# Attention over pairs of heads: packed K, V stationary, P normalised on DVE before the next maximum, transposes copied by ScalarE

## The chip, the cores and the metric

One core of one Trainium2 chip. The metric is the device time of one execution in microseconds. The kernel before takes 2364.95 us, the median of three runs (2364.1 to 2368.47).

## The reference, cut to what matters

The reference runs a small image model once: two mixers (a latent attention, then a gated linear attention), each behind a modulated norm, and then further mixers and two convolutional feed-forward blocks. The change touches the first mixer, over 768 tokens: 512 of the image (X) and 256 of the context.

```python
cq, ckv, kr, gate = split_last(h @ w_in, (384, 256, 32, 1024))
q = (rms_norm(cq, q_norm_g) @ w_uq).reshape(b, n, 16, 64 + 32)
kv = (rms_norm(ckv, kv_norm_g) @ w_ukv).reshape(b, n, 16, 64 + 64)
# image tokens: the 32 rotary columns of q and kr are rotated by position
k = concat([k_nope, broadcast(kr)], -1)
s = einsum('bqhrd,bkhd->bhrqk', q, k) * 96 ** -0.5
p = softmax(s); o = einsum('bhrqk,bkhe->bqhre', p, v)
out = (o.reshape(b, n, 1024) * silu(gate)) @ w_out
```

Image queries see all 768 keys, context queries the 256 context keys alone. All is float32; matrix products with weights are made as three products of rounded halves (high x high, low x high, high x low).

## The kernel before, in words

Activations lie with features on the partitions and the 768 tokens in the free dimension. The class `Plan` (L87) writes down in advance every PSUM tile, in TensorE's order: a key, the semaphore values that free it, and the weight tiles it takes. PSUM is four slots of 1024 columns (BANKS2, L29) and tile n uses slot n % 4; `tile` on TensorE (L404) waits until tile n - 4 has been read. Weights arrive in units of eight 128x128 tiles: SyncE loads a unit (L393), ScalarE rounds it to `whi` (`convert`, L775), POOL subtracts to get `wlo` (L1100), and TensorE waits for `wlo` at first use. ScalarE converts a unit when it comes to a tile in its own program from which the unit's first use is at most seven tiles (AHEAD) away, with three units in the air (CONV). Every engine runs its program in order, and ScalarE's and DVE's instructions each wait for the one before (`Serial`, L271).

The stage in question starts behind the input products. `kr` (L491) is made before the eight gate tiles, and DVE rotates it into rows 64 to 95 of K (L1222 to L1227). V is made for all heads (L502), copied by ScalarE, then follow the heads. A unit of work is one head h and one block q of 128 queries (UNITS, L67): 16 heads of six units, four with 768 keys and two with 256. For each unit u:

- `score` (L517), TensorE: Q block stationary, K moving, 96 rows, float32, in two records each.
- `row_max` (L1242), DVE: negated maximum over the keys.
- `softmax` (L871), ScalarE: exponential with the row sum accumulated, into `Pr`, two buffers.
- transposes of `Pr` (L558), TensorE, copied to `PT` by DVE (L1269).
- `out` (L531), TensorE: for each block of keys PT stationary and the head's 64 columns of V moving; DVE takes the reciprocal of the sum and scales the product into `O` (L1247), queries on the partitions.

The loop over u runs alike on each engine: the score, maximum and exponential of u + 2, then transposes of u, then output of u - 1. In between, once a head: the next head's Q and K (`qk`, L511; Q in 128 columns: 64 plain, 32 rotary, 32 swapped rotary; K in 64 of 128), copied by ScalarE (L865) and rotated by DVE from PSUM (`q_rope`, L1234), and one group `ada` (L456) of the conditioning product of later layers with its turn `ada_t` (L468). `ada` takes weights of 32 columns to four column groups of the array. Behind the last unit, O is transposed (L567, 48 transposes in eight tiles), multiplied by the gate on DVE (L1278), split into halves by ScalarE and DVE, and used as the moving operand of the output projection `l0` (L571).

## Time and profile before

| | us |
|---|---|
| median of the runs | 2364.95 |
| the profiled execution's own time | 2368.89 |
| its span, first to last instruction | 2367.1 |
| TensorE busy in the span | 2066.5 (87%) |
| DVE, ScalarE, POOL busy | 1143.4, 819.1, 689.7 |
| mean granted TensorE clock | 0.928 |

The profiled execution is one run on its own, 3.9 us above the median. Busy times are sums of the records of an engine; TensorE's matmuls are pipelined and their records overlap, so the rate of a group is read from the starts of its neighbours. PE is TensorE, ACT ScalarE, POOL GpSimd; a row's bracket says how long the engine was idle before it and what released it. PEclk is the granted clock, 1.00 being 2.4 GHz and 0.5 being 1.2 GHz.

### The profile page before, as it was taken

Reading aid. Unit: us, or ns where it says so; the run is one execution under the profiler, and the core shown is the slowest. Engines: PE = TensorE matmul, PEld = TensorE weight load, DVE = VectorE, ACT = ScalarE, POOL = GpSimd, SP = SyncE. Lnnn points to the kernel's source line nnn. Section 1 sums busy time; section 2 is a strip of 40 time slices with the busy share of each in tenths; the row PEclk is TensorE's granted clock in tenths of the full one; section 3 lists DMA queues with packets and bytes.
Section 4 is the critical chain, followed back from the end, with each engine's and each line's share of the span. In section 5 each row is a group of like instructions: output and inputs, shape, how many; then the busy total and the mean of one; then the engine's idle time right before and its main releaser. Section 6 shows DMA issues by size and latency. Waiting matters only on the chain.

```text
span 2367.1 us, 27756 instructions
## 1 busy us (share of the span) xinstructions
PE 2066.5 (87%) x10852; PEld 1683.4 (71%) x10852; DVE 1143.4 (48%) x1717; ACT 819.1 (35%) x1113; POOL 689.7 (29%) x304
## 2 busy tenths in 40 slices
PE   4899999999969789778484879999979997999997
PEld 3787878778858677667273658788758875878875
DVE  3331666666457577576699243313332524331332
ACT  3253232332233444543331243324332324332332
POOL 1121000000312232232135424444333542444442
PEclk9799999999979799889697989999989998999998
DMA  7111111111111101112120213332222321322321
GB/s 277 36 54 45 63 54 63 55 63 63 63 47 39 33 28 45 36 29 92 34 69 18 80 63 98 89 98 90 89 80 81 99 89 57 103 85 92 99 82 52
DMA packets 46545, 167.72 MB, mean 71 GB/s; under 512 B 5424, under 2 KB 5552, under 8 KB 46160
## 3 DMA queue, kind: packets, MB, share of 16 engines
q1 hardware_dynamic: 44496, 159.93, 21.1%
q10 hardware_dynamic: 1920, 6.02, 0.7%
q8 instruction: 87, 1.43, 0.2%
q14 instruction: 42, 0.34, 0.0%
HBM read 163.83 MB, written 2.10 MB: 70 GB/s over the span
## 4 chain that ended last, share of the span: by engine, by line
PE 72%; DVE 20%; ACT 5%; issue 2%; DMA 1%; ACTq 0%; POOL 0%; DVEq 0%
PE ps L430 19%; PE ps L431 19%; PE ps L432 19%; PE ps L527 4%; PE ps L537 3%; DVE ex L1116 2%; PE ps L558 2%; DVE hf L1116 2%; DVE acc L1116 2%; DVE sq L1116 2%; DVE Alo L1116 1%; DVE hf L1122 1%; ACT sq L792 1%; DVE tmp L1116 1%; PE ps L464 1%
## 5 line engine op out<-in xcount | busy, mean ns | idle before, releaser
L1100 POOL TENSOR_TENSOR wlo<-raw,whi 128x1024 fp32r<-128x1024 f32 x253 | 616.5, 2449 | 1550.2 <-ACT whi L775 1550.2
L430 PE MATMUL ps<-Ahi,whi 128*128 128x512 f32 (+1 forms) x1328 | 529.8, 399 | 43.9 <-issue 23.5
L431 PE MATMUL ps<-Alo,whi 128*128 128x512 f32 (+1 forms) x1328 | 522.8, 394 | 0.0
L432 PE MATMUL ps<-Ahi,wlo 128*128 128x512 f32 (+1 forms) x1328 | 517.0, 389 | 0.0
L775 ACT ACTIVATE whi<-raw 128x1024 fp32r<-128x1024 f32 x253 | 259.9, 1055 | 701.2 <-PE ps L432 680.2
L430 PEld LDWEIGHTS ps<-Ahi,whi 128*128 128x128 f32 x1328 | 257.6, 194 | 121.8 <-issue 38.9
L432 PEld LDWEIGHTS ps<-Ahi,wlo 128*128 128x128 f32 x1328 | 257.3, 194 | 54.1
L431 PEld LDWEIGHTS ps<-Alo,whi 128*128 128x128 f32 x1328 | 258.3, 194 | 47.8 <-issue 0.2
L1122 DVE SCALAR_TENSOR_TENSOR cv<-ps,vec,cv 128x511 f32<-128x511 f32 (+1 forms) x176 | 131.9, 750 | 320.6 <-ACT cv L792 315.9
L430 PE MATMUL ps<-Fhi,whi 128*128 128x512 f32 x416 | 167.3, 402 | 12.9 <-DVE Flo L1116 12.8
L431 PE MATMUL ps<-Flo,whi 128*128 128x512 f32 x416 | 165.5, 398 | 0.0
L1116 DVE TENSOR_TENSOR X<-ps,X 128x512 f32<-128x512 f32 x48 | 33.3, 693 | 270.9 <-PE ps L432 270.9
L432 PE MATMUL ps<-Fhi,wlo 128*128 128x512 f32 x416 | 164.0, 394 | 0.0
L792 ACT ACTIVATE Pr<-ps,small 128x768 f32<-128x768 f32 (+1 forms) x96 | 72.9, 760 | 197.3 <-DVE small L1245 119.2
L527 PE MATMUL ps<-K,Q 96*128 96x256 f32 (+1 forms) x320 | 119.4, 489 | 8.3 <-ACT Pr L792 4.8
L537 PE MATMUL ps<-V,PT 128*128 128x64 f32 x896 | 110.7, 269 | 0.3 <-DVE PT L1269 0.3
L537 PEld LDWEIGHTS ps<-V,PT 128*128 128x128 f32 x896 | 107.5, 192 | 0.4 <-issue 0.4
L430 PEld LDWEIGHTS ps<-Fhi,whi 128*128 128x128 f32 x416 | 79.0, 190 | 37.6 <-DVE Flo L1116 20.1
L1245 DVE TENSOR_REDUCE small<-ps 128x1 f32<-128x768 f32 (+1 forms) x96 | 74.9, 780 | 50.0 <-PE ps L527 46.2
L452 PE MATMUL ps<-acc,ones 128*128 128x512 f32 (+1 forms) x36 | 26.8, 860 | 80.5 <-DVE acc L1116 80.5
L430 PE MATMUL ps<-Hhi,whi 128*128 128x512 f32 x224 | 80.9, 361 | 14.6 <-issue 9.0
L432 PEld LDWEIGHTS ps<-Fhi,wlo 128*128 128x128 f32 x416 | 79.3, 191 | 18.2
(231 smaller groups left out, 3227.3 us busy)
## 6 DMA issues: line engine op xcount, KB each, us to landing
raw<-in_units SPq DMA_DIRECT2D x301, 512.0 KB, 3.6
X<-in_xT ACTq DMA_DIRECT2D x1, 2048.0 KB, 12.8
out_xT<-X SPq DMA_DIRECT2D x8, 256.0 KB, 2.0
CX<-in_ctxT ACTq DMA_DIRECT2D x1, 1024.0 KB, 15.1
masks<-in_masks ACTq DMA_DIRECT2D x1, 512.0 KB, 3.5
gmw<-in_gmw ACTq DMA_DIRECT2D x1, 384.0 KB, 2.8
bs<-in_bs ACTq DMA_DIRECT2D x1, 384.0 KB, 3.8
vec<-in_vec ACTq DMA_DIRECT2D x1, 312.5 KB, 4.5
```

Of the source, the lines that this page charges most:

```text
L430: nc.tensor.matmul(out, sh, mh, start=first, stop=False)
L431: nc.tensor.matmul(out, sh, ml, start=False, stop=False)
L432: return nc.tensor.matmul(out, sl, mh, start=False, stop=last)
L527: last = nc.tensor.matmul(ps[:, o0:o0 + c1 - c0], Q[0:96, h % 2, q * P:(q + 1) * P], K[0:96, h % 2, c0:c1], start=True, stop=True)
L537: last = nc.tensor.matmul(ps[:, 0:HV], PT[:, u % 2, i * P:(i + 1) * P], V[:, t, h * HV:(h + 1) * HV], start=i == 0, stop=i == len(keys) - 1)
L558: last = nc.tensor.transpose(ps[:, i * P:(i + 1) * P], Pr[:, u % 2, i * P:(i + 1) * P], ident[:, :])
L775: nc.scalar.activation(whi[:, s % CONV, :], raw[:, c % RAW, :], ACT.Copy).then_inc(sem("whi"), 1)
L792: do(nc.scalar.activation(out, in_, f, scale=scale, **kw), sem_name)
L1100: nc.gpsimd.tensor_tensor(wlo[:, s % CONV, :], raw[:, plan.unit_at[("split", s)] % RAW, :], whi[:, s % CONV, :].bitcast(fp32), ALU.subtrac ...
L1116: do(TTi(out, x, y, op), s)
L1122: do(STTi(out, x, sc, y, op0, op1), s)
L1245: do(nc.vector.tensor_reduce(small[:, 0, u % 8:u % 8 + 1], ps[:, 0:n], AX.X, MAX, negate=True), "mx")
```

## The change

- Heads go in pairs: a unit is (head 2p + i, block q), and the two heads of a pair alternate. The loop over u keeps score, maximum and exponential two units ahead. `Pr` has three buffers.
- K of both heads of a pair comes from one product of 128 columns (64 each), and ScalarE copies each half to its head's K. The first head of a pair has its plain rows at 0 to 63 and rotary rows at 64 to 95; the second has rotary rows at 32 to 63, plain rows at 64 to 127, and rows 0 to 31 of its K cleared once by POOL. Q of a head is copied whole by ScalarE, and DVE rotates it from SBUF in three operations.
- DVE takes the reciprocal of unit u + 1's sum and scales its `Pr` (`inverse`), and only then takes the maximum of u + 2. ScalarE copies the transposes of both heads.
- The output product has V's 64 columns stationary and PT moving. The first head's goes to partitions 0 to 63, the second's to 64 to 127 of one tile, for both heads at once, with features on the partitions as the projection wants them. DVE multiplies it by the gate in place, in `gate0`. The transposes of O and their tiles are gone.
- When a pair is complete, ScalarE makes its high half (`pair_high`, in the second step of the next pair) and POOL its low half (`pair_low`). POOL's program takes the clearing of K and these low halves ahead of the weight unit that ScalarE converts after the scores named in `before_split`.
- PSUM slots in attention are assigned: scores 0 and 1 by u % 2; the output and the second head's transposes 2; the first head's transposes, Q, K, `ada` and `ada_t` 3. Elsewhere the four rotate.
- `kr` is made behind the gate tiles and goes to both layouts of K on DVE behind the norm of ckv; Q of heads 0 and 1 and K of pair 0 are made before V. The weights uq, uk and win0 are laid out to match.

```diff
-UNITS = [(h, q) for h in range(H) for q in range(TN)]
+PAIRS = H // 2
+UNITS = [(2 * p + i, q) for p in range(PAIRS) for q in range(TN) for i in range(2)]
...
+            slot = (slots or range(BANKS2))[self.turn % len(slots or range(BANKS2))]
+            self.turn += 1
+            self.slot.append(slot)
+            self.before.append(self.in_slot.get(slot))
+            self.in_slot[slot] = n
...
+        def queries0(h, slots=None):
+            tile(("Q", h), [("q_raw", h + 1)], [("uq", k, h) for k in range(3)], slots=slots)
+        def keys0(p, slots=None):
+            tile(("K", p), [("k_nope", 2 * p + 2)], [("uk", k, p) for k in range(2)], slots=slots)
...
         def score(u):
-            tile(("S", u), [("p", u + 1)])
+            tile(("S", u), [("p", u + 1)], slots=[u % 2])
+        def out(p, q):
+            tile(("O", p, q), [("og", TN * p + q + 1)], slots=[2])
...
+            tile(("PT", u), [(("pta", "ptb")[i], u // 2 + 1)], slots=[3 - i])
+            if i:
+                if q < 2 and p + 1 < PAIRS:
+                    queries0(2 * p + 2 + q, [3])
+                if q == 2 and p + 1 < PAIRS:
+                    keys0(p + 1, [3])
+                if q in (2, 4):
+                    ada(*more[2 * p + (q - 2) // 2], slots=[3])
+                if q in (3, 5):
+                    ada_t(*more[2 * p + (q - 3) // 2], slots=[3])
...
-        V, O = place(8704, "V", [TN, D]), place(14848, "O", [TN, D])
+        V, Ohi = place(8704, "V", [TN, D]), place(14848, "Ohi", [KD, N], fp22)
+        Olo = place(2560, "Olo", [KD, N], fp22)
...
+        Q, K = (place(28672 + 3072 * i, n, [2, 2, N]) for i, n in enumerate(["Q", "K"]))
+        Pr, PT, arow = sq, hf, rstd
...
             def score(u):
                 h, q = UNITS[u]
+                p, i = divmod(h, 2)
                 ps = tile(("S", u))
...
+                    pe.wait_ge(sem("kz"), 1)
+                rows = slice(0, 128 if i else 96)
                 for c0, c1 in (BOTH if q < TX else [(T, N)]):
                     o0 = c0 if q < TX else 0
-                    last = nc.tensor.matmul(ps[:, o0:o0 + c1 - c0], Q[0:96, h % 2, q * P:(q + 1) * P],
-                                            K[0:96, h % 2, c0:c1], start=True, stop=True)
+                    last = nc.tensor.matmul(ps[:, o0:o0 + c1 - c0], Q[rows, p % 2, i, q * P:(q + 1) * P],
+                                            K[rows, p % 2, i, c0:c1], start=True, stop=True)
                 done(last)
-            def out(u):
-                h, q = UNITS[u]
-                ps = tile(("O", u))
-                pe.wait_ge(sem("pt"), u + 1)
+            def out(p, q):
+                ps = tile(("O", p, q))
+                pe.wait_ge(sem("pta"), TN * p + q + 1)
+                pe.wait_ge(sem("ptb"), TN * p + q + 1)
                 keys = unit_keys(q)
-                for i, t in enumerate(keys):
-                    last = nc.tensor.matmul(ps[:, 0:HV], PT[:, u % 2, i * P:(i + 1) * P],
-                                            V[:, t, h * HV:(h + 1) * HV], start=i == 0, stop=i == len(keys) - 1)
+                for n, t in enumerate(keys):
+                    for i in range(2):
+                        h = 2 * p + i
+                        last = nc.tensor.matmul(ps[64 * i:64 * i + 64, 0:P], V[:, t, h * HV:(h + 1) * HV],
+                                                PT[:, i, n * P:(n + 1) * P], start=n == 0, stop=n == len(keys) - 1)
                 done(last)
...
+                p, q, i = u // (2 * TN), u // 2 % TN, u % 2
                 if u + 2 < NU:
                     score(u + 2)
+                if i == 0 and u:
+                    out(*divmod(u // 2 - 1, TN))
                 ps = tile(("PT", u))
-                pe.wait_ge(sem("p"), u + 1)
-                for i in range(len(unit_keys(UNITS[u][1]))):
-                    last = nc.tensor.transpose(ps[:, i * P:(i + 1) * P], Pr[:, u % 2, i * P:(i + 1) * P], ident[:, :])
+                pe.wait_ge(sem("pn"), u + 1)
+                for n in range(len(unit_keys(q))):
+                    last = nc.tensor.transpose(ps[:, n * P:(n + 1) * P], Pr[:, u % 3, n * P:(n + 1) * P], ident[:, :])
                 done(last)
-                if u:
-                    out(u - 1)
-            out(NU - 1)
+                if i:
+                    if q < 2 and p + 1 < PAIRS:
+                        queries0(2 * p + 2 + q)
+                    if q == 2 and p + 1 < PAIRS:
+                        keys0(p + 1)
+                    if q in (2, 4):
+                        ada(*more[2 * p + (q - 2) // 2])
+                    if q in (3, 5):
+                        ada_t(*more[2 * p + (q - 3) // 2])
+            out(PAIRS - 1, TN - 1)
             for m in range(8):
-                ps = tile(("OT", m))
-                pe.wait_ge(sem("o"), NU)
-                for t in range(TN):
-                    last = nc.tensor.transpose(ps[:, t * P:(t + 1) * P], O[:, t, m * P:(m + 1) * P], ident[:, :])
+                ps = tile(("l0", m))
+                for k in range(KD):
+                    pe.wait_ge(sem("ol"), k + 1)
+                    w = tuple(weights(("l0", m), k))
+                    for c0, c1 in BOTH:
+                        last = product(ps[:, c0:c1], w, (Ohi[:, k, c0:c1], Olo[:, k, c0:c1]), k == 0, k == KD - 1)
                 done(last)
-            for m in range(8):
-                tile(("l0", m))
-                done(linear(("l0", m), Ahi, Alo, 0, SAT["attn"] + 1, BOTH))
...
+            def queries0(h):
+                ps = psum(("Q", h))
+                act(Q[:, h // 2 % 2, h % 2, :], ps[:, 0:N], ACT.Copy, sem_name="q_raw")
+            def keys0(p):
+                ps = psum(("K", p))
+                for i, r in enumerate([slice(0, 64), slice(64, 128)]):
+                    act(K[r, p % 2, i, :], ps[r, 0:N], ACT.Copy, None, sc, "k_nope")
...
             def softmax(u):
                 n = P * len(unit_keys(UNITS[u][1]))
                 ps = psum(("S", u))
-                if u >= 2:
-                    ac.wait_ge(sem("psum"), plan.index[("PT", u - 2)] + 1)
+                if u >= 3:
+                    ac.wait_ge(sem("psum"), plan.index[("PT", u - 3)] + 1)
                 ac.wait_ge(sem("mx"), u + 1)
-                act(Pr[:, u % 2, 0:n], ps[:, 0:n], ACT.Exp, small[:, 0, u % 8:u % 8 + 1], 1.0, "p",
+                act(Pr[:, u % 3, 0:n], ps[:, 0:n], ACT.Exp, small[:, 0, u % 8:u % 8 + 1], 1.0, "p",
                     small[:, 1, u % 8:u % 8 + 1])
-            qk(0)
+            def pair_high(p):
+                ac.wait_ge(sem("og"), TN * p + TN)
+                act(Ohi[:, p, :], gate0[:, p, :], ACT.Copy, sem_name="oh")
             softmax(0)
             softmax(1)
             for u in range(NU):
-                if u % TN == 1 and u // TN + 1 < H:
-                    qk(u // TN + 1)
+                p, q, i = u // (2 * TN), u // 2 % TN, u % 2
                 if u + 2 < NU:
                     softmax(u + 2)
-            for m in range(8):
-                psum(("OT", m))
-                high(Ahi[:, m, :])
+                n = P * len(unit_keys(q))
+                ps = psum(("PT", u))
+                act(PT[:, i, 0:n], ps[:, 0:n], ACT.Copy, sem_name=("pta", "ptb")[i])
+                if i:
+                    if q < 2 and p + 1 < PAIRS:
+                        queries0(2 * p + 2 + q)
+                    if q == 2 and p + 1 < PAIRS:
+                        keys0(p + 1)
+                    if q == 1 and p:
+                        pair_high(p - 1)
+            pair_high(PAIRS - 1)
...
+            def pair_low(p):
+                po.wait_ge(sem("oh"), p + 1)
+                nc.gpsimd.tensor_tensor(Olo[:, p, :], gate0[:, p, :], Ohi[:, p, :].bitcast(fp32),
+                                        ALU.subtract).then_inc(sem("ol"), 1)
+            def before_split(n):
+                while attended[0] < NU and plan.index[("S", attended[0])] <= n:
+                    u = attended[0]
+                    if u == 0:
+                        po.wait_ge(sem("lo"), SAT["ckv"] + 2)
+                        nc.gpsimd.memset(K[0:32, :, 1, :], 0.0).then_inc(sem("kz"), 1)
+                    if u // (2 * TN) and u % (2 * TN) == 5:
+                        pair_low(u // (2 * TN) - 1)
+                    attended[0] += 1
+                    if attended[0] == NU:
+                        pair_low(PAIRS - 1)
+            attended = [0]
...
             def q_rope(h):
-                ps = psum(("Q", h))
-                ve.wait_ge(sem("q_nope"), h + 1)
-                tt(Q[r, h % 2, 0:T], ps[r, 0:T], rope[r, :], MUL, "q_rope")
-                tt(acc[r, 0:T], ps[r2, 0:T], rope[r2, :], MUL, "q_rope")
-                tt(Q[r, h % 2, 0:T], Q[r, h % 2, 0:T], acc[r, 0:T], ADD, "q_rope")
-                do(nc.vector.tensor_copy(Q[r, h % 2, T:N], ps[r, T:N]), "q_rope")
+                ve.wait_ge(sem("q_raw"), h + 1)
+                r, r2 = ROWS[h % 2]
+                q = Q[:, h // 2 % 2, h % 2, :]
+                tt(acc[r, 0:T], q[r2, 0:T], rope[r2, :], MUL, "q_rope")
+                tt(q[r, 0:T], q[r, 0:T], rope[r, :], MUL, "q_rope")
+                tt(q[r, 0:T], q[r, 0:T], acc[r, 0:T], ADD, "q_rope")
...
-            def out(u):
-                h, q = UNITS[u]
+            def inverse(u):
                 ve.wait_ge(sem("p"), u + 1)
+                n = P * len(unit_keys(UNITS[u][1]))
                 do(nc.vector.reciprocal(small[:, 2, u % 8:u % 8 + 1], small[:, 1, u % 8:u % 8 + 1]))
-                ps = psum(("O", u))
-                ts(O[:, q, h * HV:(h + 1) * HV], ps[:, 0:HV], small[:, 2, u % 8:u % 8 + 1], None, MUL, s="o")
+                ts(Pr[:, u % 3, 0:n], Pr[:, u % 3, 0:n], small[:, 2, u % 8:u % 8 + 1], None, MUL, s="pn")
+            def out(p, q):
+                ps = psum(("O", p, q))
+                g = gate0[:, p, q * P:(q + 1) * P]
+                ve.wait_ge(sem("gate0"), p + 1)
+                tt(g, ps[:, 0:P], g, MUL, "og")
...
+            q_rope(1)
             row_max(0)
             row_max(1)
+            inverse(0)
             for u in range(NU):
-                if u % TN == 1 and u // TN + 1 < H:
-                    q_rope(u // TN + 1)
-                if u % TN == 5:
-                    ada_t(*more[u // TN])
+                p, q, i = u // (2 * TN), u // 2 % TN, u % 2
+                if u + 1 < NU:
+                    inverse(u + 1)
                 if u + 2 < NU:
                     row_max(u + 2)
-                n = P * len(unit_keys(UNITS[u][1]))
-                ps = psum(("PT", u))
-                do(nc.vector.tensor_copy(PT[:, u % 2, 0:n], ps[:, 0:n]), "pt")
-                if u:
-                    out(u - 1)
-            out(NU - 1)
+                if i == 0:
+                    if u:
+                        out(*divmod(u // 2 - 1, TN))
+                if i:
+                    if q < 2 and p + 1 < PAIRS:
+                        q_rope(2 * p + 2 + q)
+                    if q in (2, 4):
+                        ada(*more[2 * p + (q - 2) // 2])
+                    if q in (3, 5):
+                        ada_t(*more[2 * p + (q - 3) // 2])
+            out(PAIRS - 1, TN - 1)
             scales(1)
-            for m in range(8):
-                ps = psum(("OT", m))
-                b = to_split(N)
-                ve.wait_ge(sem("gate0"), m + 1)
-                tt(b, ps[:, 0:N], gate0[:, m, :], MUL, "hf")
-                queued(Ahi[:, m, :], Alo[:, m, :])
-            flush()
```

## Rows read from the trace of the kernel before

**Rows 1.** The page, parts 1, 4 and 5: busy time; the last chain; a group

```profile
PE 2066.5 (87%) x10852; PEld 1683.4 (71%) x10852; DVE 1143.4 (48%) x1717; ACT 819.1 (35%) x1113; POOL 689.7 (29%) x304
...
PE 72%; DVE 20%; ACT 5%; issue 2%; DMA 1%; ACTq 0%; POOL 0%; DVEq 0%
...
L775 ACT ACTIVATE whi<-raw 128x1024 fp32r<-128x1024 f32 x253 | 259.9, 1055 | 701.2 <-PE ps L432 680.2
```

**Rows 2.** Stages: us; PE, PEld, DVE, ACT, POOL busy (x); PEclk; DMA share; GB/s

```profile
196.50:223.73 27.23, 22.57 (x106) 18.08 (x104) 4.28 (x4) 11.97 (x12) 4.72 (x2) 1.00 0.06 21
318.48:341.83 23.35, 22.76 (x170) 18.67 (x170) 15.12 (x31) 6.73 (x15) 0.00 (x0) 1.00 0.13 46
224.00:590.00 366.00, 356.81 (x2663) 291.77 (x2662) 236.79 (x466) 113.98 (x230) 18.98 (x8) 1.00 0.17 58
590.00:605.04 15.04, 10.81 (x77) 9.88 (x76) 11.61 (x21) 6.56 (x7) 4.96 (x2) 0.86 0.17 65
...
770.00:1170.00 400.00, 303.70 (x1577) 252.48 (x1577) 271.56 (x440) 173.81 (x233) 106.72 (x54) 0.83 0.13 42
```

**Rows 3.** Timeline, PE, within one head: start us, us, instruction, [idle before <-releaser]

```profile
318.48 1.56 PE L527 MATMUL ps<-K,Q 96*128 96x512 f32 x4 [0.32 <-ACT Pr L792]
...
323.34 0.48 PE L430 MATMUL ps<-Chi,whi 128*128 128x512 f32 x1
...
328.69 1.46 PE L527 MATMUL ps<-K,Q 96*128 96x512 f32 x4
329.98 0.82 PE L558 MATMUL ps<-ident,Pr 128*128 128x128 f32 x6
330.63 1.45 PE L537 MATMUL ps<-V,PT 128*128 128x64 f32 x12
...
333.23 1.45 PE L537 MATMUL ps<-V,PT 128*128 128x64 f32 x12
334.61 1.08 PE L464 MATMUL ps<-raw,cnd 128*32 128x128 f32 x32
335.62 0.70 PE L527 MATMUL ps<-K,Q 96*128 96x256 f32 x2
```

**Rows 4.** Timeline, DVE, the same head

```profile
320.14 0.96 DVE L1245 TENSOR_REDUCE small<-ps 128x1 f32<-128x768 f32 x1 [1.65 <-PE ps L527]
...
321.60 0.16 DVE L1250 RECIPROCAL small<-small 128x1 f32<-128x1 f32 x1
321.80 0.28 DVE L1119 TENSOR_SCALAR O<-ps,small 128x64 f32<-128x64 f32 x1
...
327.77 0.69 DVE L1116 TENSOR_TENSOR Q<-ps,rope 32x512 f32<-32x512 f32 x1 [3.05 <-ACT Q L792]
...
335.83 0.42 DVE L1196 COPY hf<-ps 128x256 f32<-128x256 f32 x1 [0.75 <-PE ps L464]
```

**Rows 5.** Timeline, ACT, the same head

```profile
321.22 0.90 ACT L792 ACTIVATE Pr<-ps,small 128x768 f32<-128x768 f32 x1 [2.79 <-DVE small L1245]
322.02 0.19 ACT L792 ACTIVATION_READ_ACCUMULATOR Pr<-ps,small 128x1 f32 x1
...
326.84 0.81 ACT L792 ACTIVATE Q<-ps 64x768 f32<-64x768 f32 x1 [2.53 <-PE ps L432]
```

**Rows 6.** Source line 1119 in the late mixer: ns min/median/max

```profile
L1119 DVE TENSOR_SCALAR mV<-mV,mst x4: 620/2564/2611, 1228.8 to 1236.6; 128x768 f32<-128x768 f32 x4
```

**Rows 7.** Timeline, POOL, over the instructions of Rows 6

```profile
1227.97 8.23 POOL L1100 TENSOR_TENSOR wlo<-raw,whi 128x1024 fp32r<-128x1024 f32 x3 [15.09 <-ACT whi L775]
```

**Rows 8.** Groups of POOL by line: busy, mean ns, idle before

```profile
L1100 POOL TENSOR_TENSOR wlo<-raw,whi 128x1024 fp32r<-128x1024 f32 x253 | 616.5, 2449 | 1550.2 <-ACT whi L775 1550.2
...
L1105 POOL TENSOR_SCALAR_AFFINE_SELECT gmw<-gmw 128x768 f32<-128x768 f32 x1 | 0.9, 866 | 0.0
```

**Rows 9.** Timeline, ACT, between values and first score

```profile
213.68 1.02 ACT L792 ACTIVATE V<-ps 128x1024 f32<-128x1024 f32 x1 [1.78 <-PE ps L432]
214.73 1.28 ACT L862 ACT_TABLE_LOAD   x1
```

137 lines of the change are left out of this document (62 added, 75 removed).

## The prediction

> **What bounds the kernel now.** I read the page first. TensorE is busy for 87% of the span, and 72% of the chain that ended last is TensorE's [rows 1]: it is the bound of most stages, so a change counts by what it takes off TensorE or makes TensorE wait. The change lies between 196.5 and 605.04 us. In the stage table [rows 2] the reader should see that attention repeats every 23.35 us a head, with TensorE busy for 22.76 of these, DVE for 15.12 and ScalarE for 6.73, and that over 224 to 590 the clock was 1.00 (the full 2.4 GHz level). The two seams are worse: TensorE idles 4.7 of 27.23 us before the first score and 4.2 of 15.04 us before the output projection, where the clock averages 0.86.
>
> The timelines [rows 3, 4, 5] give the durations and, as differences between engines, the latencies. TensorE, start to next start: scores of 768 keys 1.29 us (328.69 to 329.98), six transposes 0.65, Q and K products of a head 5.35, so three fifths, 3.24 with the first one's 0.04, for Q and 2.11 for K. A score's start to its row maximum's is 1.66, of which 0.37 is tail; the maximum takes 0.96, then 0.12 to the exponential, which ends 0.99 later with its accumulator read.
>
> **What it takes off TensorE.** Per pair of heads. One K product instead of two: -2.1 us. Output products: today 12 records of 107 ns per unit of six keys (the 1.45 of the row less its overlapping tail is 1.29). The new form streams 128 columns instead of 64 but uses 64 columns of the array per head. That two column groups run side by side is shown by the conditioning group: 32 records in 1.01 us, 31 ns each, where its 32-column weights go to four groups in turn [rows 3]. With two groups I take 12 rounds of 109 ns, 1.31 us for both heads instead of 2.58. Getting in costs 0.09 (333.23 to 334.61 is 1.38, not 1.29) and I take as much for getting out: 1.5 us for six keys, 0.64 for two, 7.3 a pair instead of 12.0. Bounds: 2.6 us if the groups take turns, 0.7 if four-fold. The Trainium skill, "TensorEngine Tiling (Array Packing)", Key Properties, says that changing the tiling mode drains TensorE, which speaks against 48 such groups; with the trace's 0.09 each way they cost 9 us of TensorE's time in all, which the 1.5 and 0.64 hold; without the rule TensorE's work would be 1.1 a pair less, and the sum the same as long as TensorE waits. So TensorE's work in a pair falls from 45.5 (2 x 22.76) to about 37.0: scores 12.0, transposes 6.1, outputs 7.3, Q 6.4, K 2.1, conditioning 3.1. If that work still set the pace, a pair would gain up to 46.7 - 37.0 = 9.7 us, 78 in all. The rest asks whether it does.
>
> **What it puts in its place.** DVE must now take unit u+1's inverse and scale P before the maximum of u+2. This closes a loop: maximum 0.96, 0.12, exponential 0.99, 0.12, inverse, next maximum. The scaling is new; the nearest row is a 128x768 tensor_scalar in SBUF, 620 ns at least but 2564 in the median [rows 6], where POOL was busy [rows 7]. Alone I take 0.62, with 0.20 for the reciprocal 0.86. A unit of 768 costs 3.09, one of 256 1.8. The second wait: the output sits in the slot that the second head's transposes need, and is released by a DVE product with the gate (128 wide; between the 0.28 for 64 and 0.42 for 256 columns of rows 4, I take 0.29). The third: the rotation of Q stands in DVE's queue before the next inverse, three operations of 0.69, 2.14 with gaps, after ScalarE's copy of all of Q (0.81, as for 64 rows). The transposes' copies go from DVE (0.96) to ScalarE (0.81), but queue there behind the next exponential, and the output product waits for them.
>
> **One pair, walked.** Clock at the first score of the pair, made while the pair before ends.
> - Units 0 to 2: maximum 1.66 to 2.62, exponential to 3.73, inverse 3.85 to 4.70; maximum 4.72, exponential 5.80 to 6.79, then the copy of the last transposes to 7.20, inverse to 7.77; maximum to 8.76. TensorE waits for that copy until 7.30, then output, transposes, score, transposes to 10.43.
> - First Q: its weights are converted by ScalarE 7.22 to 8.28 and by POOL 2.40 more, so it starts at 10.85.
> - A Q step is Q 3.24, tail 0.26, copy 0.81, 0.12, rotation 2.14, inverse 0.86, maximum 0.99, gate product 0.29, 0.15, transposes 0.65: 9.51. TensorE's own work in it is 8.5. Second Q: 20.40.
> - Next Q step: its copy is 0.4 late, and POOL starts the low half of the finished pair under the rotation. DVE is held while POOL runs [rows 6, 7]: 1.84 (three quarters of the 2449 ns of [rows 8]). K starts at 32.20.
> - K ends at 34.3. Conditioning uses the same slot, and the slot is free only after exponential 7 (34.23 to 35.22), a transposes' copy to 36.05 and two K copies to 37.70: TensorE idles 3.5 us. Its copy is on DVE at 39.02 to 39.45, before inverse 7, to 40.33.
> - Two steps with short scores: to 43.2 and 47.95, bound by copy and conditioning in one slot and by outputs waiting for the second copy.
> So a pair takes **47.95 us against 46.70 now**, though TensorE works 37. Taking 0 or the full 2.4 for each of the two POOL meetings gives 45.7 to 50.2.
>
> **The seams and the sum.** Before: now the first score is at 223.73. Moving kr changes no work on TensorE; two Q and one K product (8.6) go ahead of V, whose last copy starts at 213.68, then 222.3. The old 3.5 us wait for the rotation goes. But POOL clears K's unused rows only behind the next conversion, which ScalarE starts after the copy (1.02) and a table load (1.28) [rows 9]: 224.6; conversion 1.06 [rows 1], POOL 2.40, clearing 1536 columns in about 1.6 (768 took 0.866 [rows 8]; bounds 0.1 and 3.7): first score 229.8, **+6.1**.
> After: the last pair has no Q or K. Its conditioning ends at 36.2, its last transposes at 38.0. ScalarE then makes three conversions (3.2) before the last two copies; the last output ends at 41.4, gate product 42.1, high half 43.05, low half on POOL 44.95, and only behind it POOL's low half of the first weights, 47.4: projection at 47.5.
> First pair 44.8 (a start without predecessors saves 3.1), six of 47.95, last 47.5: 380.0 against the 381.3 from 223.73 to 605.04. So **-1.3**: the 48 output transposes and the splits behind them, which fill most of 590 to 605.04 now, are gone, but seven slower pairs and POOL's tail take their place.
> Clock: TensorE would be busy for 77% of a pair. The nearest stage, 770 to 1170, is busy for 76% and has a clock of 0.83, a third of it at 1.2 GHz [rows 2]. For a pair that is 16 us at half pace, 8 us of work, of which 41% is on the chain (3.24 and 0.65 of 9.51): 3.3 us. The other end is 0, as in attention now. My gaps are fewer but two exceed 3 us, so 2.0 a pair, **+14** for seven (0 to 23).
> Sum: 6.1 - 1.3 + 14 = +18.8 on the profiled execution's own 2368.9 (span 2367.1), 2387.7; that execution lies 3.9 above the median of 2364.95, so **2384**.
>
> **Rivals.** (a) The chain is as I say but full clock holds and POOL's work falls where DVE does not need it: the pair is 45.7, the sum 6.1 - 1.3 - 16 = -11: 2354, faster. For it: attention now has clock 1.00. Against: TensorE never idled 3 us in it. (b) The other side, by one mechanism: two units of run-ahead hide the loop through DVE and ScalarE, and TensorE stays the bound. At full clock it makes the kernel over 0.2% faster from a pair of 46.6 us down (6.1 - 1.3 + 4.7 over seven pairs is 1.36 below 47.95), and at 37 with two waits of 1 us, 39, it gives 6.1 - 1.3 - 7 x 8.95 = -58: 2307. For it: DVE has 8 us free per head now; against: the waits are ordered, not filled. (c) The two column groups take turns: +1.1 per long output group, hidden in Q steps, about 3 a pair: 2405. (d) K's clearing or POOL costs nothing: 2378, inside the forecast.
>
> **Numbers.** Forecast 0.6, (a) 0.2, (b) 0.1, (c) 0.1. The range takes in (a)'s end and the clock's bounds and the pair's: 2345 to 2410; (b) and half of each tail are outside. Under 0.2% (4.7 us), about what a measurement of this kernel can tell from no change, counts as same. Faster is (b), most of (a) and a corner of the forecast: 0.28; same 0.11; slower 0.61.
>
> **What would show it.** Right: a pair near 48 us; Q starts 9.5 us apart; TensorE idle before the second head's transposes until DVE's gate product, and 3 us before conditioning behind K's copies; output records at 55 ns; clock under 0.95; the first score near 230. Wrong: a pair under 45 us, or scaling that stays at 0.62 while POOL runs.

## The result, and the profile after

The kernel after takes **2384.6 us**, the median of four runs (2380.55 to 2384.85), against 2365.53 for the kernel before in runs beside it (2364.1 to 2368.47). The ratio is 1.0075, with an interval of 1.0063 to 1.0087: slower by 19 us. The profiled execution took 2384.85 us, its span is 2382.8 and its mean granted clock 0.911.

The page again first, parts 1, 4 and 5, to be read against [rows 1]:

```profile
PE 2022.3 (85%) x10708; PEld 1616.6 (68%) x10708; DVE 1092.1 (46%) x1643; ACT 880.6 (37%) x1207; POOL 700.7 (29%) x311
...
PE 66%; DVE 21%; ACT 7%; issue 3%; DMA 1%; POOL 1%; ACTq 0%; DVEq 0%
...
L554 PE MATMUL ps<-K,Q 96*128 96x256 f32 (+3 forms) x320 | 119.3, 489 | 7.4 <-POOL K L1149 7.4
```

TensorE is busy for 44 us less, as intended, and the kernel is slower: TensorE's part of the chain fell from 72% to 66%, and what it lost went to DVE, ScalarE, POOL and issue. The last line says that in all its 320 records the score product had one wait of note, 7.4 us for POOL's clearing of K. The stage table of the kernel after, to be read against [rows 2] (us, then busy time and records of PE, PEld, DVE, ACT and POOL, then granted clock, DMA share, GB/s): the start, 48 us across two pairs at clock 0.96, the first seven pairs, a pair of low clock, and the last pair.

```profile
196.50:228.86 32.36, 25.00 (x120) 20.31 (x119) 11.13 (x18) 12.67 (x13) 6.05 (x3) 0.92 0.08 19
333.00:381.00 48.00, 40.65 (x328) 29.58 (x328) 26.65 (x52) 22.74 (x43) 4.58 (x2) 0.96 0.16 55
229.00:575.00 346.00, 291.84 (x2272) 211.04 (x2272) 182.92 (x358) 160.07 (x288) 27.14 (x12) 0.94 0.15 51
...
472.00:524.00 52.00, 44.40 (x348) 32.50 (x336) 26.64 (x52) 23.56 (x43) 4.58 (x2) 0.90 0.16 52
...
575.00:623.00 48.00, 34.95 (x312) 24.59 (x305) 22.58 (x53) 24.14 (x46) 6.03 (x4) 0.89 0.20 67
```

From first score to first score the seven pairs take 47.1, 50.5, 48.6, 49.1, 48.3, 51.8 and 50.9 us, where a pair took 46.7 before. The first score is at 228.86 instead of 223.73 (+5.1), the output projection starts at 623.02 instead of 605.04 (+18.0), and from there to the end the kernel takes 2.3 us less (1759.8 against 1762.1). So the loss lies in the stage that the change touches.

Now one pair, whose first score is at 326.42. Of the timeline of TensorE I show, up to the conditioning product, each record that had to wait for more than 0.5 us, with a score, an output group and transposes that did not wait between them (compare [rows 3]):

```profile
326.42 1.56 PE L554 MATMUL ps<-K,Q 96*128 96x512 f32 x4
...
333.73 0.66 PE L567 MATMUL ps<-hf,V 128*64 128x128 f32 x8 [1.11 <-ACT hf L824]
...
341.88 1.53 PE L567 MATMUL ps<-hf,V 128*64 128x128 f32 x24
343.34 0.87 PE L584 MATMUL ps<-ident,sq 128*128 128x128 f32 x6
344.05 1.46 PE L554 MATMUL ps<-K,Q 128*128 128x512 f32 x4
346.02 0.87 PE L584 MATMUL ps<-ident,sq 128*128 128x128 f32 x6 [0.51 <-DVE gate L1185]
347.64 0.50 PE L448 MATMUL ps<-Chi,whi 128*128 128x512 f32 x1 [0.75 <-ACT hf L824]
...
357.91 0.87 PE L584 MATMUL ps<-ident,sq 128*128 128x128 f32 x6 [2.00 <-DVE gate L1185]
359.54 0.51 PE L448 MATMUL ps<-Chi,whi 128*128 128x512 f32 x1 [0.75 <-ACT hf L824]
364.92 1.08 PE L482 MATMUL ps<-raw,cnd 128*32 128x128 f32 x32 [1.79 <-ACT K L824]
```

The first wait, 1.11, is of the output product for ScalarE's copy of the transposes. Behind it the reader should see three kinds of wait in series. The second head's transposes (L584) wait for DVE's gate product, which frees slot 2; Q and K (L448) wait for ScalarE's copy of the first head's transposes, which frees slot 3; conditioning (L482) waits in the same slot for K's two copies. The table of waits over attention (229 to 620) gives the sum, the number and the longest of two of these kinds:

```profile
PE ps L584 <- DVE gate L1185: 16.4, 14, 2.4
PE ps L482 <- ACT K L824: 13.7, 7, 2.4
```

Behind the first score, no wait of TensorE in attention is longer than 2.4 us. The timeline of DVE over the second Q step, against [rows 4], shows what DVE does meanwhile, and the timeline of POOL shows why one instruction of it is three times too long:

```profile
352.79 0.68 DVE L1185 TENSOR_TENSOR Q<-Q,rope 32x512 f32<-32x512 f32 x1
353.50 2.19 DVE L1185 TENSOR_TENSOR Q<-Q,acc 32x512 f32<-32x512 f32 x1
355.72 0.16 DVE L1323 RECIPROCAL small<-small 128x1 f32<-128x1 f32 x1
355.92 0.62 DVE L1188 TENSOR_SCALAR sq<-sq,small 128x768 f32<-128x768 f32 x1
356.57 0.96 DVE L1318 TENSOR_REDUCE small<-ps 128x1 f32<-128x768 f32 x1
357.57 0.29 DVE L1185 TENSOR_TENSOR gate<-ps,gate 128x128 f32<-128x128 f32 x1
```

```profile
352.92 2.23 POOL L1140 TENSOR_TENSOR Olo<-gate,Ohi 128x768 fp32r<-128x768 f32 x1 [15.80 <-ACT Ohi L824]
```

Rotation, inverse, scaling and maximum run back to back on DVE; DVE is the pace of these two steps, and the gate product that TensorE waits for stands behind all of them. The addition of the rotation takes 2.19 instead of 0.68 because POOL makes the finished pair's low half at the same time; the run with the high half moved, below, tests this.

### The profile page after: what moved, and what is told of

It is laid out like the page before. It is cut to its first block, busy times and chain, and to the rows that moved or that the text cites. A ratio compares the mean times of both kernels' runs of the same rounds, so it can differ in the third digit from the quotient of the medians.

```text
span 2382.8 us, 27369 instructions
## 1 busy us (share of the span) xinstructions
PE 2022.3 (85%) x10708; PEld 1616.6 (68%) x10708; DVE 1092.1 (46%) x1643; ACT 880.6 (37%) x1207; POOL 700.7 (29%) x311
## 4 chain that ended last, share of the span: by engine, by line
PE 66%; DVE 21%; ACT 7%; issue 3%; DMA 1%; POOL 1%; ACTq 0%; DVEq 0%
PE ps L448 19%; PE ps L450 18%; PE ps L449 18%; DVE ex L1185 2%; DVE acc L1185 2%; PE ps L554 2%; ACT sq L824 2%; PE ps L567 2%; DVE sq L1185 2%; DVE small L1318 1%; DVE hf L1185 1%; DVE Alo L1185 1%; DVE hf L1191 1%; DVE tmp L1185 1%; DVE Q L1185 1%
## 5 line engine op out<-in xcount | busy, mean ns | idle before, releaser
L448 PE MATMUL ps<-Ahi,whi 128*128 128x512 f32 x1200 | 485.0, 404 | 41.6 <-issue 23.5
L450 PE MATMUL ps<-Ahi,wlo 128*128 128x512 f32 x1200 | 474.4, 395 | 0.0
L449 PE MATMUL ps<-Alo,whi 128*128 128x512 f32 x1200 | 474.1, 395 | 0.0
L448 PEld LDWEIGHTS ps<-Ahi,whi 128*128 128x128 f32 x1200 | 232.7, 194 | 112.3 <-issue 38.9
L450 PEld LDWEIGHTS ps<-Ahi,wlo 128*128 128x128 f32 x1200 | 232.0, 193 | 51.4
L449 PEld LDWEIGHTS ps<-Alo,whi 128*128 128x128 f32 x1200 | 233.2, 194 | 46.8 <-issue 0.2
L448 PE MATMUL ps<-Fhi,whi 128*128 128x512 f32 x416 | 167.3, 402 | 12.8 <-DVE Flo L1185 12.8
L824 ACT ACTIVATE sq<-ps,small 128x768 f32<-128x768 f32 (+1 forms) x96 | 72.8, 759 | 174.6 <-DVE small L1318 169.9
L554 PE MATMUL ps<-K,Q 96*128 96x256 f32 (+3 forms) x320 | 119.3, 489 | 7.4 <-POOL K L1149 7.4
L448 PEld LDWEIGHTS ps<-Fhi,whi 128*128 128x128 f32 x416 | 79.1, 190 | 36.5 <-DVE Flo L1185 19.8
L448 PE MATMUL ps<-Hhi,whi 128*128 128x512 f32 x224 | 80.5, 359 | 14.6 <-issue 9.0
L449 PEld LDWEIGHTS ps<-Flo,whi 128*128 128x128 f32 x416 | 79.3, 191 | 15.9
L554 PEld LDWEIGHTS ps<-K,Q 96*128 96x128 f32 (+1 forms) x320 | 55.3, 196 | 43.8 <-issue 43.2
```

Source lines behind the costliest of these rows:

```text
L448: nc.tensor.matmul(out, sh, mh, start=first, stop=False)
L449: nc.tensor.matmul(out, sh, ml, start=False, stop=False)
L450: return nc.tensor.matmul(out, sl, mh, start=False, stop=last)
L554: last = nc.tensor.matmul(ps[:, o0:o0 + c1 - c0], Q[rows, p % 2, i, q * P:(q + 1) * P], K[rows, p % 2, i, c0:c1], start=True, stop=True)
L824: do(nc.scalar.activation(out, in_, f, scale=scale, **kw), sem_name)
```

## The experiments

All kernels are edits of the kernel after; medians are compared with its 2384.6. "Pair" is the mean length of the second to the seventh pair in the profiled execution (49.86 in the kernel after). The runs of one kernel spread over 4 to 16 us, so differences of 3 us are not read as anything. The kernel after was timed on one occasion; the kernel before, timed beside every group of runs, had medians of 2364.1 to 2367.2, and each ratio is taken against the one beside it. The profiled execution of a kernel lies up to 10 us from its median (conditioning ahead of K: 2364.81 against 2373.95; the high half later: 2367.47 against 2377.12), so a difference of pairs and a difference of medians need not agree.

**Rotation one step later.** The three operations move from the end of the step that makes Q to the middle of the next one.

```diff
                 if i == 0:
                     if u:
                         out(*divmod(u // 2 - 1, TN))
+                    if q in (1, 2) and p + 1 < PAIRS:
+                        q_rope(2 * p + 1 + q)
                 if i:
-                    if q < 2 and p + 1 < PAIRS:
-                        q_rope(2 * p + 2 + q)
```

> Q's rotation is taken one step later on DVE, behind the next inverse, maximum and gate product, instead of ahead of them. Theory (a chain of waits through ScalarE and DVE sets the pair): from one Q to the next is now 10.4 and 11.9 us; without the rotation in the chain TensorE's own 8.6 and the wait for the copy of the first head's transposes (0.75) remain, so about 9.0 and 9.5. That is 3.8 us a pair, seven pairs, 27 us: about 2358 us. Rival (TensorE's own work and its lower clock set the pair, the waits only show it): no more than 5 us off, 2380. Second rival (DVE's sum of work bounds, so that the rotation only moves): within 5 us of 2384.6 either way.

Measured: 2369.03 (ten runs, 2365.22 to 2377.43), ratio 1.0018 (1.0005 to 1.0030); pair 47.76. The gain is 15.6 us of the 27 expected. The Q steps did what was expected: first records at 334.05, 342.70 and, for K, 351.30, so 8.65 and 8.60 us apart instead of 10.38 and 11.90. But this gain of 5 us a pair came back as only 2.1 (3.8 expected), for conditioning then waits longer and TensorE's clock falls, as the timelines of ScalarE and TensorE and the stage table show:

```profile
354.09 0.90 ACT L824 ACTIVATE sq<-ps,small 128x768 f32<-128x768 f32 x1 [3.59 <-DVE small L1318]
...
357.65 1.93 PE L482 MATMUL ps<-raw,cnd 128*32 128x128 f32 x32 [4.05 <-ACT K L824]
...
229.00:560.00 331.00, 290.08 (x2239) 215.59 (x2237) 178.01 (x357) 159.93 (x287) 25.07 (x12) 0.91 0.16 52
```

The granted clock is 0.91 over this stretch against 0.95 over the same one of the kernel after, and conditioning takes 1.93 instead of 1.08. Once the first wait is gone the next one is the limit: ScalarE copies K only behind an exponential and a transposes' copy, and that exponential waited 3.59 for DVE's maximum, which stands in DVE's queue behind the moved rotation.

**Conditioning ahead of K.** In the step that makes K, the conditioning product goes first, in TensorE's program (shown) and in `Plan`; the programs of ScalarE and DVE stay as they are.

```diff
-                    if q == 2 and p + 1 < PAIRS:
-                        keys0(p + 1)
                     if q in (2, 4):
                         ada(*more[2 * p + (q - 2) // 2])
+                    if q == 2 and p + 1 < PAIRS:
+                        keys0(p + 1)
```

> In the third step of a pair the conditioning product goes ahead of the K product, both in slot 3. Theory: the conditioning no longer waits 1.8 to 2.6 us for K's two copies; K waits for the conditioning's copy on DVE instead (about 1.0), and the next transposes for K's copies, which two scores and an output cover. Gain 1 to 1.5 us a pair: 2375 to 2378 us. Rival (the loop of maximum, exponential and inverse is the pace there, the wait is its shadow): below 3 us off, 2382 to 2385.

Measured: 2373.95 (ten runs, 2364.81 to 2380.1), ratio 1.0031 (1.0018 to 1.0044); pair 47.76. The wait for K's copies is gone and what is left in its place is 0.61 us for DVE's copy of the conditioning product; the waits of the Q steps, 0.51, 0.75, 2.00 and 0.75, stand as they did (the second 0.75 is now ahead of conditioning). The median is 10.6 lower, 1 us better than the expected range.

**Both edits together**, to see whether they add.

> The rotation of Q one step later (as in the run of that edit alone, -15.6 us against the changed kernel) and conditioning ahead of K (-10.6 alone), together, nothing else changed. Theory of one chain with waits in series, each of which hides part of the next: with the rotation moved alone, the wait before conditioning grew from 1.8 to about 2 us of idling plus half clock; with conditioning moved alone, the Q steps stayed at 9.5 and more. Both together leave TensorE's own work in the Q steps (8.6) and no wait over 2 us, and the clock has nothing to fall for: a pair of 43 to 44 us, 2332 to 2340. Rival, the gains add: 2384.6 - 15.6 - 10.6 = 2358, a pair of 46.5.

Measured: 2340.23 (2338.04 to 2344.7), ratio 0.9900 (0.9885 to 0.9915); pair 43.63. The sum of the two gains would be 26 us, together they bring 44: the theory of waits in series holds and the additive one falls. This is the main experiment. Part of the 44 is clock: over 229 to 560 it is 0.97, where the two edits alone have 0.91 and 0.95; how much of it was not separated. The records of TensorE that start Q, conditioning and K in one pair:

```profile
326.01 0.47 PE L448 MATMUL ps<-Chi,whi 128*128 128x512 f32 x1
...
334.64 0.48 PE L448 MATMUL ps<-Chi,whi 128*128 128x512 f32 x1
...
343.45 1.08 PE L482 MATMUL ps<-raw,cnd 128*32 128x128 f32 x32
346.43 0.50 PE L448 MATMUL ps<-Chi,whi 128*128 128x512 f32 x1 [1.89 <-DVE rstd L1265]
```

The first Q step takes 8.63 and the second 8.81, with no wait over 0.5 us, so TensorE's own work sets both; one wait of 1.89 is left, for DVE.

**K cleared early.** POOL clears K's rows ahead of an earlier weight unit, before the tile of kr.

```diff
             def before_split(n):
+                if not cleared[0] and plan.index["kr"] <= n:
+                    cleared[0] = True
+                    po.wait_ge(sem("lo"), SAT["ckv"] + 2)
+                    nc.gpsimd.memset(K[0:32, :, 1, :], 0.0).then_inc(sem("kz"), 1)
...
-                    if u == 0:
-                        po.wait_ge(sem("lo"), SAT["ckv"] + 2)
-                        nc.gpsimd.memset(K[0:32, :, 1, :], 0.0).then_inc(sem("kz"), 1)
```

> POOL clears K's unused rows before the values' weights instead of behind the first weight unit of the loop. Theory: the first score starts with the end of the last V copy, at about 223.0 instead of 228.9: 5.5 us off, and up to 2 more by the clock behind the shorter gap: 2377 to 2379 us. Rival (the first score waits for DVE's rotations or K anyway): nothing, 2384.

Measured: 2380.95 (2374.97 to 2386.16), ratio 1.0065 (1.0045 to 1.0086). The clearing runs at 191.34, and the first score comes at 221.60 instead of 228.86; the median fell by 3.7, half of that 7.3, short of the 5.5 to 7.5 expected and inside the spread of the runs. In the profiled execution, which took 2374.97, the projection starts 10 us earlier.

**The last pair's low half behind the first weights of the projection**, so that POOL's three weight units don't wait for it.

```diff
-                    if attended[0] == NU:
-                        pair_low(PAIRS - 1)
...
+                if not last_low[0] and plan.index[("l0", 0)] <= n:
+                    last_low[0] = True
+                    pair_low(PAIRS - 1)
```

> The low half of the last pair goes behind the low halves of the first three weight units of the output projection on POOL. Theory: the projection starts at about 617.5 instead of 623.0, its products 0 to 6 cover the last low half: 4.5 to 6 us off, 2379 to 2380 us. Rival (the last product of the first tile then waits for POOL, which has three units before it): below 1.5 us off, 2383 to 2385.

Measured: 2381.88 (2375.86 to 2386.4), ratio 1.0069 (1.0047 to 1.0090). Again a gain of 3, below the 4.5 to 6 expected and not told from none by the medians; the trace is plainer. The last pair takes 40.8 us instead of 47.9, and TensorE's wait of 5.65 for POOL's first weights, shown further below, is gone: the projection starts at 617.71, as the theory has it (617.5). POOL's timeline shows the new order:

```profile
614.42 7.00 POOL L1171 TENSOR_TENSOR wlo<-raw,whi 128x1024 fp32r<-128x1024 f32 x3 [14.36 <-ACT whi L807]
621.38 1.84 POOL L1140 TENSOR_TENSOR Olo<-gate,Ohi 128x768 fp32r<-128x768 f32 x1
```

**No scaling of P.** DVE takes the reciprocal but leaves P as it is, so this kernel leaves the normalisation out.

```diff
-                do(nc.vector.reciprocal(small[:, 2, u % 8:u % 8 + 1], small[:, 1, u % 8:u % 8 + 1]))
-                ts(Pr[:, u % 3, 0:n], Pr[:, u % 3, 0:n], small[:, 2, u % 8:u % 8 + 1], None, MUL, s="pn")
+                do(nc.vector.reciprocal(small[:, 2, u % 8:u % 8 + 1], small[:, 1, u % 8:u % 8 + 1]), "pn")
```

> This kernel leaves out the scaling of P (DVE takes the reciprocal and does not use it), so what it computes is not normalised. Theory (the inverse stands in a chain that sets the pair): 0.65 us comes off each inverse of 768 keys and 0.38 off each of 256; in the chain of a pair stand about six of the first kind, so 4 to 4.5 us a pair and 30 us in all: 2350 to 2357 us. Rival (the scaling fits in DVE's idle time and only the order of waits matters): under 8 us off, 2377 or more.

Measured: 2358.63 (2357.27 to 2362.07), ratio 0.9965 (0.9953 to 0.9976); pair 46.43. Taking 0.65 us per long unit off an engine that is busy for 55% of a pair brings 26 us, a little less than the 28 to 35 expected: DVE is on the path.

**Column groups one after the other.** The output product does all keys of the first head, then all of the second.

```diff
-                for n, t in enumerate(keys):
-                    for i in range(2):
+                for i in range(2):
+                    for n, t in enumerate(keys):
                         h = 2 * p + i
```

> The output product runs head by head instead of alternating, so that neighbouring products use the same half of the array's columns. Theory: the two halves run side by side only when they alternate; a long group takes 2.6 instead of 1.4 us, a short one 0.9 instead of 0.6. The groups of the Q steps stay hidden, those of the short steps do not: 2 to 3 us a pair, 2400 to 2408 us. Rival (the array finds the parallel products whatever the order, or the groups are off the chain): 2384.

Measured: 2402.97 (2396.54 to 2407.98), ratio 1.0151 (1.0128 to 1.0174); pair 52.07. The same 24 records, in the timeline of TensorE:

```profile
346.32 2.46 PE L567 MATMUL ps<-hf,V 128*64 128x128 f32 x24
348.71 0.55 PE L584 MATMUL ps<-ident,sq 128*128 128x128 f32 x3
```

From start to next start 2.39 us, where the kernel after takes 1.46 (341.88 to 343.34 above). The last row counts three transposes because the view ends there. So side by side is real, 61 ns a record with the switch back included, but only when consecutive records go to different groups.

**The high half two steps later**, which moves POOL's low half off the second rotation.

```diff
-                    if q == 1 and p:
+                    if q == 3 and p:
```

> The high half of a finished pair is made on ScalarE two steps later in the next pair (behind q = 3 instead of q = 1), and POOL's low half, which waits for it, then runs later too, off the rotation of the second Q. Nothing else is changed. Theory that DVE held by POOL costs the second Q step about 1.8 us a pair: 7 pairs give -12, with a little clock -14: 2370 to 2376. Rival, the held rotation is hidden behind other waits, or the low half meets DVE elsewhere in the same chain: 2382 to 2386.

Measured: 2377.12 (2367.47 to 2379.43), ratio 1.0060 (1.0043 to 1.0077); pair 47.82. The direction is the theory's; 2377.12, a gain of 7.5, lies between its 2370 to 2376 and the rival's 2382 to 2386, nearer the theory. The profiled execution, the fastest of the five, shows more, 17 us, so the size stays open between the two. DVE's timeline has the addition at its own length again (`350.87 0.68`), the wait before the second head's transposes falls from 2.00 to 0.50, and part of it comes back in the wait for K's copies (1.79 before) and in a slower conditioning group (1.94 for 1.08):

```profile
353.78 0.88 PE L584 MATMUL ps<-ident,sq 128*128 128x128 f32 x6 [0.50 <-DVE gate L1185]
...
360.09 1.94 PE L482 MATMUL ps<-raw,cnd 128*32 128x128 f32 x32 [2.36 <-ACT K L824]
```

**The maximum of u + 2 ahead of the scaling of u + 1**, the opposite of the order in the change's title.

```diff
-                if u + 1 < NU:
-                    inverse(u + 1)
                 if u + 2 < NU:
                     row_max(u + 2)
+                if u + 1 < NU:
+                    inverse(u + 1)
```

> DVE takes the maximum of u + 2 ahead of the inverse of u + 1. Theory: the next exponential no longer waits for the inverse (0.86), which gives about 0.9 in the first step, 0.9 before K's copies and 0.3 in each short step, while a Q step keeps its length: 2 us a pair, 2368 to 2373 us. Rival (what the exponential gains the transposes lose, since the inverse comes 0.99 later): within 4 us of 2384.6.

Measured: 2360.79 (ten runs, 2353.76 to 2364.53), ratio 0.9975 (0.9964 to 0.9987); pair 47.33. The gain of 24 us is larger than the 12 to 17 expected, and this one exchange of two calls makes the change a gain over the kernel before. The timeline of TensorE shows Q, Q and K:

```profile
329.70 0.47 PE L448 MATMUL ps<-Chi,whi 128*128 128x512 f32 x1 [0.53 <-POOL wlo L1169]
...
339.23 0.51 PE L448 MATMUL ps<-Chi,whi 128*128 128x512 f32 x1
...
349.52 0.87 PE L584 MATMUL ps<-ident,sq 128*128 128x128 f32 x6 [2.00 <-DVE gate L1185]
350.29 0.79 PE L448 MATMUL ps<-Chi,whi 128*128 128x512 f32 x1
```

The waits for the gate product are the same 0.51 and 2.00; the two of 0.75 for ScalarE's copy are gone, and the steps are 9.53 and 11.06. The exponential now starts before the scaling (337.34 against 337.46 in the first Q step), so ScalarE reaches the copy of the first head's transposes in time, as its timeline shows: the copy follows the exponential at once and is done at 339.18, and Q starts at 339.23.

```profile
337.34 0.90 ACT L824 ACTIVATE sq<-ps,small 128x768 f32<-128x768 f32 x1 [3.33 <-DVE small L1318]
...
338.37 0.81 ACT L824 ACTIVATE hf<-ps 128x768 f32<-128x768 f32 x1
```

The two Q steps give 1.7 of the 2.5 us that a pair gained. In the first step of the pair the output's wait for ScalarE falls from 1.11 to 0.34, but Q then waits 0.53 for POOL's weights. I had looked for the gain in DVE's queue, with the Q steps unchanged; most of it came through ScalarE's, in the Q steps.

**The first four edits together** (rotation, conditioning, clearing, last low half).

> The four edits of the first call together: rotation one step later, conditioning ahead of K, early clearing, last low half behind three weight units. If their gains simply add (15.6, 10.7, 3.7, 2.7): 2352 us. Theory (each removed wait had let the next one show, as the wait before the conditioning grew from 1.8 to 4 us when the rotation left the chain, so the first two are worth more together): pairs of 43 to 44 us against 49.9 now, 2333 to 2342 us. Rival (the edits remove the same wait twice): 2358 or more.

Measured: 2327.86 (2326.15 to 2330.27), ratio 0.9836 (0.9821 to 0.9851); pair 43.42, last pair 41.7, clock over these pairs 0.98. Below the expectation, and 39 us faster than the kernel before beside it. Against the first two edits together (2340.23) the other two bring 12.4 us here, where alone their medians showed 3.7 and 2.7: the first score is at 223.02 instead of 229.12 and the last pair takes 41.7 instead of 47.4.

**The four, and the maximum ahead of the scaling besides.**

> The four edits together (rotation a step later, conditioning ahead of K, K cleared early, the last pair's low half behind the first weights) with, besides, the maximum of u + 2 ahead of the scaling of u + 1 on DVE. If the loop over DVE and ScalarE still sets part of a pair, the maximum's 0.99 us comes off that part: a pair of 43.4 goes to about 42.5, the kernel from 2327.9 to 2318 to 2323. Rival: with the rotation off the path TensorE already sets the Q steps, and what is left (the copy of conditioning on DVE before K, 1.9 us a pair, and two waits for the copy of transposes) doesn't depend on that order: 2325 to 2330.

Measured: 2325.66 (2319.44 to 2331.52), ratio 0.9835 (0.9814 to 0.9856); pair 43.88. The rival holds: the edit that brought 24 us alone brings nothing here, because the waits of 0.75 before Q that it removed are already gone. What it still takes off the first output's wait (1.11 to 0.34) comes back as 0.52 before the first Q, for POOL's weights, and as a wait of 2.40 instead of 1.94 before K.

**The four, and the second rotation behind DVE's copy of conditioning.** In the four together one wait of 1.9 us a pair is left, before K.

```diff
-                    if q in (1, 2) and p + 1 < PAIRS:
+                    if q == 1 and p + 1 < PAIRS:
                         q_rope(2 * p + 1 + q)
...
                         ada(*more[2 * p + (q - 2) // 2])
+                    if q == 2 and p + 1 < PAIRS:
+                        q_rope(2 * p + 3)
```

> The four edits together, and in them the rotation of the second Q on DVE put behind DVE's copy of the conditioning product instead of half a step ahead of it. With the four edits TensorE waits 1.9 us a pair before K, for that copy, which stands behind the rotation, an inverse and a maximum. Theory: the copy then starts when the conditioning product ends, K comes 1.1 us earlier, and the rotation (2.1 us) lies beside K and short scores: 7 pairs give -8, 2317 to 2322. Rival, the rotation then holds the inverse of the next unit, and TensorE waits as long for that, before the transposes behind K: 2326 to 2335.

Measured: **2310.92** (2305.13 to 2320.96), ratio 0.9778 (0.9754 to 0.9802); pair 41.36. It beats the kernel before by 53 us and is faster than expected. TensorE's wait before K and the stage table:

```profile
332.13 0.50 PE L448 MATMUL ps<-Chi,whi 128*128 128x512 f32 x1 [0.62 <-DVE rstd L1269]
...
229.00:540.00 311.00, 288.85 (x2462) 214.59 (x2462) 188.88 (x391) 174.46 (x315) 26.86 (x13) 0.99 0.18 62
```

The wait shrank by 1.3, as the theory says, and the pair by 2.1, so some of the gain is clock: with no wait over 1.2 us left in this pair the clock was 1.00 in it and 0.99 over the stage, where the four edits alone have 0.98. Attention had 1.00 before the change. TensorE is now busy for 93% of the stage.

## Why the prediction was right

The forecast was 2384.0 and the kernel takes 2384.6. By its own steps:

- **TensorE's work.** Taken as 37.0 a pair, down from 45.5, but the two are not the same measure: 45.5 is busy time, with the tails of the records, and 37.0 is a sum from start to start, which for a pair before is 43.9 (scores 12.0, transposes 6.1, outputs 12.0, Q and K 10.7, conditioning 3.1). The gain is thus 6.9, not 8.5, and the traces bear it out in busy time: 45.5 before, 38.6 in a pair at clock 1.00 of the run with rotation and conditioning moved together. It doesn't touch the forecast, in which TensorE waits; it would make the rivals with TensorE as the bound dearer by up to 1.6 a pair. A long output group takes 1.46, as against 1.5 predicted. The rival in which the groups take turns was false of the change, and its price, 1.1 a group and 3 a pair, near what the serial form shows: 0.93 and 2.2 a pair. The Trainium skill, "TensorEngine Tiling (Array Packing)", Key Properties, says that a change of the tiling mode drains TensorE; the trace agrees, with 1.38 from a score to the outputs (340.50 to 341.88) where 1.29 goes to transposes, and 1.46 for the group where twelve rounds of 109 ns are 1.31. That is 61 ns a record and not the 55 given as a sign.
- **The chain.** Its links are the forecast's: scaling 0.62, gate product 0.29, rotation three times 0.68. First Q 10.84 us behind the first score (10.85 predicted), K 33.12 (32.20), conditioning 38.50 (about 37.8), pair 48.60 (47.95 without the clock's term). One sign did not come: TensorE was to idle 3.5 us before conditioning and idled 1.79, at most 2.4 in any pair. The slot was held about as long as predicted, but K took 3.6 us and not 2.1, for its later records ran at 1.2 GHz (0.63 for a record of 512 that takes 0.40 at 2.4 GHz), so that K's copies waited for K and not for ScalarE: part of what I had as idle time was work at the lower clock.
- **The missed step.** The second Q came at 21.22, not 20.40, 10.38 behind the first instead of 9.55. I had let Q follow the transposes at once; it waits 0.75 for ScalarE's copy of the first head's transposes, since Q has the same slot. That wait stands twice in a pair, and it is what the edit of the maximum removed. It was partly made up: the 0.4 by which Q's second copy was to be late did not occur, and POOL held DVE for less.
- **DVE held by POOL.** 1.84 predicted for the second Q step, 1.51 measured (2.19 against 0.68). Ahead of the first Q, POOL's weight unit of 334.76 to 337.12 met one scaling: 1.04 instead of 0.62. The run with the high half moved gives it 7.5 us in all by the medians. The recorded lower bound of 45.7 for a pair does not follow from the walk as written: without its 1.84 it is 46.1, which makes rival (a) 2357 instead of 2354.
- **The start.** First score 229.8 predicted, 228.86 measured; clearing K took 1.37, not 1.6:

```profile
225.07 2.34 POOL L1169 TENSOR_TENSOR wlo<-raw,whi 128x1024 fp32r<-128x1024 f32 x1 [25.14 <-ACT whi L807]
227.35 1.37 POOL L1149 MEMSET K<- 32x1536 f32 x1
228.86 6.67 PE L554 MATMUL ps<-K,Q 96*128 96x512 f32 x12 [7.36 <-POOL K L1149]
```

- **The end.** The last pair was predicted at 47.5 up to the projection and took 47.9, with the order foreseen: three conversions, high half, low half, weights, seen here on POOL and TensorE:

```profile
618.78 1.80 POOL L1140 TENSOR_TENSOR Olo<-gate,Ohi 128x768 fp32r<-128x768 f32 x1 [19.55 <-ACT Ohi L824]
620.54 6.99 POOL L1169 TENSOR_TENSOR wlo<-raw,whi 128x1024 fp32r<-128x1024 f32 x3
...
623.02 0.77 PE L448 MATMUL ps<-Ohi,whi 128*128 128x512 f32 x1 [5.65 <-POOL wlo L1169]
```

- **The clock.** 2.0 a pair predicted, on top of 47.95. No pair of the kernel after has full clock: the three of clock 0.96 or 0.97 take 48.3 to 49.1 us, the two of 0.93 take 50.5 and 50.9, the one of 0.90 takes 51.8. What the first step down costs can be read where pairs of one execution differ in clock alone, as in the stage table of the run with rotation and conditioning moved together:

```profile
403.17:445.61 42.44, 38.63 (x332) 28.70 (x328) 25.88 (x52) 23.34 (x44) 4.17 (x2) 1.00 0.19 63
359.16:403.17 44.01, 40.16 (x333) 29.82 (x329) 25.94 (x52) 23.35 (x44) 4.17 (x2) 0.96 0.18 61
```

That is 1.6 us; in the last run it is 1.2 (42.4 at 0.96, 41.1 and 41.2 at 1.00); and in the kernel after the pairs of 0.93 are 2.1 above those of 0.96. The six pairs have 0.943 in the mean, so by these rows the clock costs 2 to 3.5 us of their 49.86, an estimate, and a pair without it would be 46.4 to 47.9. The walked 47.95 is thus at the high end and the 2.0 at the low end, and 47.95 + 2.0 = 49.95 meets 49.86 in part because the two offset each other. No run separates them.
- **The sum.** It too was lucky. The stage was to cost 18.8 (6.1 - 1.3 + 14) and the projection starts 18.0 later (5.1 at the first score, 12.9 in the pairs); the rest of the kernel, taken as unchanged, took 2.3 less. So the profiled execution took 2384.85 where the sum on it gave 2387.7. The forecast then went down by 3.9, because the profiled execution before lay that far above its median, while the one after lies 0.25 above its own. These errors of 2 to 4 us cancel to 0.6.

The rivals: full clock with POOL harmless is wrong on both counts; that two units of run-ahead hide the loop is refuted by the run without scaling, since the scaling, 0.65 us of DVE's work a long unit, could not then be worth 26 us. It was, however, the right picture of what the change could have been: with most of the waits taken out the pair is 41.4 (39 by the rival's sum, which leans on the 37.0), and the kernel lies on the fast side of the one before.

## What to carry to other kernels

When work is taken off the bounding engine, write down for every buffer who frees it and what stands ahead of that instruction in its engine's queue: here some 7 us of TensorE's work a pair was gained, and all of it was lost to a lower clock and to waits for instructions that were short themselves but stood behind others. Waits in series hide one another, so test fixes together as well as alone (16 and 11 us alone, 44 together; and 24 alone, nothing behind the others). Order a queue by who waits for the result: the copy that frees a slot goes ahead of work whose result is needed half a step later.
